# Low parts of the gate weights: a negating copy on ACT and an adding transfer instead of a subtraction on VectorE

## The diff under test

In the fast steps ACT writes the negated raw weights, rounded to fp32r, into `w_lo[1]` right after it has written `w_hi[1]`. GpSimd then issues a transfer that reads the same half of the weights from HBM again and adds it to `w_lo[1]`. The subtraction on DVE is gone. PE waits for the transfer's semaphore, and SyncE loads the next weights into `w_raw[1]` once ACT has read it for the second time.

```diff
+            def split_gate(layer, i, half):     # GpSimd
+                step, at_half = step_of(layer, i), slice(half * UNIT_HALF, (half + 1) * UNIT_HALF)
+                pool.wait_ge(gate_negated, 2 * step + half + 1)
+                pool.dma_start(w_lo[1][:, at_half], w_up[2 * (i + UP_STEPS * layer) + 1][:, at_half], accum_op=ADD).then_inc(gate_split[half], 16)
...
+            for i in range(PLAIN, UP_STEPS):    # GpSimd, ahead of split_late of the layer
+                for half in range(2):
+                    split_gate(0, i, half)
...
                 nc.scalar.activation(w_hi[1][:, at_half], w_raw[1][:, at_half], ACT.Copy).then_inc(gate_rounded, 1)
+                nc.scalar.activation(w_lo[1][:, at_half], w_raw[1][:, at_half], ACT.Copy, scale=-1.0).then_inc(gate_negated, 1)
...
-            def split_gate(layer, i, half):     # DVE, called at three places of a step
-                at_half = slice(half * UNIT_HALF, (half + 1) * UNIT_HALF)
-                dve.wait_ge(gate_rounded, 2 * step_of(layer, i) + half + 1)
-                V.tensor_tensor(w_lo[1][:, at_half], w_raw[1][:, at_half], as_f32(w_hi[1][:, at_half]), SUB).then_inc(gate_split, 1)
...
                 if k % KH == 0:                 # PE, chunks 0 and 4
-                    pe.wait_ge(gate_split, 2 * step + k // KH + 1)
+                    pe.wait_ge(gate_split[k // KH], 16 * (step + 1))
```

More of the change, by code:

```diff
@@ L317, in build @@
         op_rounded, op_split, product_done = sem("op_rounded"), sem("op_split"), sem("product_done")
-        gate_rounded, gate_split, gate_done = sem("gate_rounded"), sem("gate_split"), sem("gate_done")
+        gate_rounded, gate_negated, gate_split, gate_done = sem("gate_rounded"), sem("gate_negated"), sems("gate_split"), sem("gate_done")
         first_copied, second_copied, fifth_copied, low_copied = sem("first_copied"), sem("second_copied"), sem("fifth_copied"), sem("low_copied")
@@ L452, in _ @@
                         else:
-                            sp.wait_ge(gate_split, 2 * before - 1)
+                            sp.wait_ge(gate_negated, 2 * before - 1)
                         sp.dma_start(w_raw[u][:, 0:UNIT_HALF], w_up[source + u][:, 0:UNIT_HALF]).then_inc(near_loaded[u], 16)
@@ L458, in _ @@
                         elif i > PLAIN:
-                            sp.wait_ge(gate_split, 2 * before)
+                            sp.wait_ge(gate_negated, 2 * before)
                         sp.dma_start(w_raw[u][:, UNIT_HALF:UNIT], w_up[source + u][:, UNIT_HALF:UNIT]).then_inc(far_loaded[u], 16)
@@ L463, in _ @@
                 sp.dma_start(w_raw[0][:, 0:DOWN_UNIT], w_down[2 * DOWN_STEPS * layer]).then_inc(raw_loaded[0], 16)
-                sp.wait_ge(gate_split, 2 * FAST * (layer + 1))
+                sp.wait_ge(gate_negated, 2 * FAST * (layer + 1))
                 sp.dma_start(w_raw[1][:, 0:DOWN_UNIT], w_down[1 + 2 * DOWN_STEPS * layer]).then_inc(raw_loaded[1], 16)
@@ L591, in _ @@
             nc.gpsimd.tensor_tensor(band_first[:, :, 0:START], as_f32(plain[:, :, P:P + START]), as_f32(starts), ADD).then_inc(first_rounded, 1)
+            for i in range(PLAIN, UP_STEPS):
+                for half in range(2):
+                    split_gate(1, i, half)
             for c in range(LATE):
@@ L1272, in plain_step @@
                     split_unit(1, m + i + 1, UNIT)
-                else:
-                    split_gate(layer, PLAIN, 0)
                 for t in range(2 if i < EARLY // 2 else 0):
@@ L1308, in behind_gate @@
                     split_mixed(layer, 4)
-                if i == PLAIN - 1:
-                    split_gate(layer, PLAIN, 1)
             def scale_h(layer, first, last):
@@ L1387, in fast_step @@
                     use_gate(layer, i - 1, 0)
-                    split_gate(layer, i, 1)
                     use_gate(layer, i - 1, 1)
@@ L1406, in fast_step @@
                     split_op(layer, i + 1, 5)
-                    split_gate(layer, i + 1, 0)
                 conv_rest(layer, i, 0)
```

## The computation

```python
D_FF = 2816
def conv_ffn(h, w_up, w_dw, b_dw, w_down):
    up = jnp.einsum("bsd,df->bsf", h, w_up)            # 1024 -> 2 * 2816, float32
    act, gate = up[..., :D_FF], up[..., D_FF:]
    act = causal_dwconv(act, w_dw, b_dw)               # width 3
    return jnp.einsum("bsf,fd->bsd", jax.nn.silu(act) * gate, w_down)
...
for i in range(2):
    x = x + mixer_i(rmsnorm(x, norm_mix[i]))
    x = x + conv_ffn(rmsnorm(x, norm_ffn[i]), w_up[i], w_dw[i], b_dw[i], w_down[i])
```

## Where the time went without the edit

| | before |
|---|---|
| time, median of 3 runs | 929.28 us (929.25 to 929.65) |
| the profiled execution, its own time | 928.98 us |
| its span | 927.2 us |
| PE busy | 916.2 us (99%) |
| PE weight loads busy | 791.6 us (85%) |
| DVE busy | 613.3 us (66%) |
| ACT busy | 430.2 us (46%) |
| GpSimd (POOL) busy | 139.2 us (15%) |
| chain that ended last, PE's share | 97% |
| moved by DMA | 90.03 MB, mean 97 GB/s |
| DMA queue q1: share of the time of 16 engines | 28.2% for 88.72 MB |

### One profiled run, no edit

The page is one execution under the profiler, slowest core; times in us unless marked ns, Lnnn a source line. Parts: engine busy times, 40 slices in busy tenths (PEclk is TensorE's granted clock), DMA queues, the critical chain, the costliest instruction groups (busy, mean ns, idle before and its releaser), DMA issues.

```text
span 927.2 us, 13912 instructions
## 1 busy us (share of the span) xinstructions
PE 916.2 (99%) x5532; PEld 791.6 (85%) x5532; DVE 613.3 (66%) x819; ACT 430.2 (46%) x645; POOL 139.2 (15%) x110
## 2 busy tenths in 40 slices
PE   8999999999999999999999999999999999999997
PEld 7888898888889999988888898888999999888887
DVE  6999986579986666756343468899676666633333
ACT  7653566456444445563222455563545445422330
POOL 0574834000000000056000020000000002800000
PEclk9999999999999999999999999999999999999999
DMA  7323030322223332212323341222222332222212
GB/s 262 116 91 115 9 110 21 117 91 92 69 87 117 93 136 91 92 63 94 125 68 118 112 136 52 95 105 68 92 92 99 125 123 80 94 89 98 93 63 91
DMA packets 22616, 90.03 MB, mean 97 GB/s; under 512 B 2976, under 2 KB 6304, under 8 KB 19104
## 3 DMA queue, kind: packets, MB, share of 16 engines
q1 hardware_dynamic: 21984, 88.72, 28.2%
q10 hardware_dynamic: 576, 0.52, 0.2%
HBM read 86.09 MB, written 2.10 MB: 95 GB/s over the span
## 4 chain that ended last, share of the span: by engine, by line
PE 97%; POOL 1%; DMA 1%; issue 0%; SPq 0%; ACT 0%; DVE 0%; DVEq 0%
PE bank L1530 18%; PE bank L1531 18%; PE bank L1532 18%; PE bank L1843 6%; PE bank L1844 6%; PE bank L1845 5%; PE bank L1823 5%; PE bank L1822 5%; PE bank L1821 5%; PE bank L1572 2%; PE bank L1590 1%; PE bank L1958 1%; DMA w_raw<-w_pw 1%; PE bank L1596 0%; PE bank L1926 0%; PE bank L1607 0%
## 5 line engine op out<-in xcount | busy, mean ns | idle before, releaser
L1043 DVE TENSOR_TENSOR w_lo<-w_raw,w_hi 128x1408 fp32r<-128x1408 f32 (+2 forms) x53 | 99.2, 1872 | 70.2 <-ACT w_hi L604 69.3
L1531 PE MATMUL bank<-u_lo,w_hi 128*128 128x512 f32 (+1 forms) x374 | 140.8, 377 | 0.0
L604 ACT ACTIVATE w_hi<-w_raw 128x1408 fp32r<-128x1408 f32 (+2 forms) x59 | 93.8, 1590 | 98.5 <-PE bank L1532 97.5
L480 POOL TENSOR_TENSOR u_lo<-u_sum,late_hi 128x512 fp32r<-128x512 f32 x32 | 52.1, 1670 | 488.3 <-ACT late_hi L909 488.3
L1530 PE MATMUL bank<-late_hi,w_hi 128*128 128x512 f32 (+1 forms) x272 | 102.6, 377 | 0.0
L1532 PE MATMUL bank<-late_hi,w_lo 128*128 128x512 f32 (+1 forms) x272 | 102.4, 377 | 0.0
L1530 PE MATMUL bank<-f_hi,w_hi 128*128 128x512 f32 x240 | 94.0, 392 | 0.0
L1532 PE MATMUL bank<-f_hi,w_lo 128*128 128x512 f32 x240 | 93.4, 389 | 0.0
L1531 PE MATMUL bank<-f_lo,w_hi 128*128 128x512 f32 x240 | 93.4, 389 | 0.0
L1843 PE MATMUL bank<-as_is,w_hi 128*128 128x512 f32 x224 | 88.3, 394 | 0.0
L1844 PE MATMUL bank<-as_is,w_hi 128*128 128x512 f32 x224 | 88.2, 394 | 0.0
(11 more groups left out here) (262 smaller groups left out, 2178.3 us busy)
## 6 DMA issues: line engine op xcount, KB each, us to landing
w_raw<-w_up SPq DMA_DIRECT2D x56, 512.0 KB, 4.4
w_raw<-w_down SPq DMA_DIRECT2D x32, 704.0 KB, 4.0
w_raw<-w_up SPq DMA_DIRECT2D x16, 1024.0 KB, 4.9
w_raw<-w_pw SPq DMA_DIRECT2D x11, 1024.0 KB, 5.1
x_res<-x SPq DMA_DIRECT2D x3, 512.0 KB, 7.2
out<-out_sb SPq DMA_DIRECT2D x12, 128.0 KB, 2.1
w_raw<-w_pw SPq DMA_DIRECT2D x4, 256.0 KB, 7.0
gathered<-stage SPq DMA_DIRECT2D x32, 32.0 KB, 2.3
```

The costliest lines, as they stand in the source:

```text
L604: nc.scalar.activation(w_hi[s][:, 0:columns], w_raw[s][:, 0:columns], ACT.Copy).then_inc(w_rounded[s], 1)
L1043: V.tensor_tensor(w_lo[s][:, 0:columns], w_raw[s][:, 0:columns], as_f32(w_hi[s][:, 0:columns]), SUB).then_inc(w_split[s], 1)
L1531: M.matmul(dst, a, lo, start=False, stop=False)
```

## Expected

The prediction took TensorE (PE) to bound the fast steps, with freed DVE time worth nothing. One stall of about 6.4 us per layer, 13 us together, added to 929.3 us gave 942 us, range 936 to 962.

## Timing with the edit

The kernel now needs 2.5% more time.

| | before | after |
|---|---|---|
| time, median | 929.26 us (929.18 to 929.65) | 953.11 us (952.5 to 954.03) |
| ratio | | 1.0246, 95% interval 1.0215 to 1.0277 |
| span of the profiled execution | 927.2 us | 950.7 us |
| PE busy | 916.2 us (99%) | 922.1 us (97%) |
| DVE busy | 613.3 us | 581.4 us |

A forecast was written before the change was run, and what follows sets the result against it.

The forecast's parts named there:

- The DVE time that the change frees buys nothing: Fast steps: the 28 subtractions of about 1.2 us taken from DVE are off the path and buy nothing by themselves.
- No slack in the first fast step of a layer: First fast step: ACT may start rounding only after the last plain product, at 271.52; PE stalls once in each layer.
- The transfer takes 5.5 to 9 us, likeliest 7, so each stall is 6.4 us and the sum 13 us: First fast step: low part stands at 280.5 instead of 274.1, so PE stalls about 6.4 us per layer, 13 together.
- The later steps have 8 us of slack for the first half, enough for 7 us: Later fast steps: half 0 negated by about 350.4, chunk 0 at about 358.5; a 10 us transfer would lose 2 us each.
- Nothing gives the stall back: After the first fast step of each layer: nothing later gives the 6.4 us stall back, since PE is full.

## Review

### Why the prediction was right in kind and short in size

**What caused the 23.85 us.** In the first fast step of each layer the low parts of the first half of the gate weights come too late. PE stood still for 8.9 and 8.6 us (17.5 us), ran at half clock for some microseconds behind each wait (4.4 us lost), and lost 1.3 us at two waits for a delayed copy of ACT. With the subtraction put back on VectorE in those two steps alone, and the other 24 of 28 halves left as changed, the kernel took 930.52 us against 929.96 before, ratio 1.0009 (0.9999 to 1.0019).

- *The DVE time that the change frees buys nothing.* Right for PE: DVE was busy for 32 us less, and the fast steps, 144.9 us in each layer before, took 146.9 and 148.7 us. PE had no wait in them that could go away.
- *No slack in the first fast step of a layer, since ACT may not write the tile before the last plain product ends; one stall per layer.* Right: PE waited for the transfer twice in the whole execution.
- *The transfer takes 5.5 to 9 us, likeliest 7, so each stall is 6.4 us and the sum 13 us.* This is the term that was mis-sized. The transfer took 9.16 and 8.98 us, at the upper end of that range, and the stalls 8.9 and 8.6 us. Without loads beside it, it takes 5.7 us: with the next two loads of raw weights held back until it had landed, PE waited 5.4 and 5.2 us, and the kernel took 945.76 us. The rest, 3.4 us in the first layer, came from those two loads, for which the estimate had no term. The first of them waits for VectorE, which was now free sooner, so they were issued at 273.51 instead of 275.71, just ahead of the transfer at 273.75. So the freed DVE time, which the prediction took as worth nothing, let a competitor out 2.2 us earlier. What the loads would have cost at their old time, no run shows. The second half's transfer on the same queue, also in flight, cost nothing: with it held back too, the kernel took 945.47 us.
- *The later steps have 8 us of slack for the first half, enough for 7 us.* Right: there the first halves landed after 5.5 to 5.8 us, and no later step waited for a transfer. The second halves took up to 8.5 us, within their longer slack.
- *Left out: the clock.* The sum had no term for it. In the first layer the granted clock was at 1.00 from 274.5 to 277.0, while PE stood, at 0.51 from 277.0 to 283.0 and at 0.50 from 283.0 to 287.0, when PE worked again; matmuls of 512 columns started 0.42 us apart instead of 0.24. That cost 2.0 us in the first layer and 2.4 us in the second. With PE kept busy by idle matmuls for 7.75 us of the wait the clock stayed at 1.00, and the fast steps of the second layer took 145.2 us instead of 148.7. The whole kernel then took 951.32 us, 21.4 us more than the kernel before instead of 23.85, a gain that the intervals of the two ratios do not set apart; the first layer fell 2.7 us behind at four waits for ACT.
- *Nothing gives the stall back.* Right: the fast steps behind it were not shorter, and from the down projection of the first layer to the fast steps of the second it was 229.6 us before and after.

The sum with the measured sizes: 12.8 us of stalls as forecast, 4.7 us for the longer stalls (17.5 - 12.8), 4.4 us for the clock and 1.3 us at the waits for ACT give 23.2 us of the 23.5 us in the span. That 953.11 us lies inside the range of 936 to 962 us is in part luck: with the longest transfer that the prediction allowed, 9 us, its own sum gives about 946 us, and what filled the rest was the clock and ACT, which it did not name.

### What to carry to other kernels

Where an operation moves from an engine to a transfer, look for the one place where its result is needed at once, often the first step of a stage, and leave the old way there: here 4 of 28 halves held the whole loss. Ask what the relieved engine will do with its time: if it releases loads, they go out earlier and share the DMA engines with the transfer that is awaited. To a stall of TensorE add the stretch at half clock behind it: here stalls of 5.2 to 8.9 us were each followed by one that cost 1.8 to 2.5 us.

### What the runs showed of the hardware that was not expected

- A transfer of 512 KB from HBM that adds to a tile in SBUF took 5.5 to 5.8 us from issue to landing where no load ran beside it, and on average 2.95 us of all 16 DMA engines, against 1.6 us for a plain load: about 177 GB/s against 328. The Trainium skill, DMA: Bandwidth & Descriptors, section Anatomy of one DMA — SWDGE (gpsimd) path, fits a DMA by a fixed 2.0 us plus its bytes at 436 GB/s; an estimate from that fit is 3.2 us for 512 KB, and for a transfer that adds the measured 5.7 us decides.
- Two plain loads on SyncE's queue, issued 0.24 us ahead, delayed such a transfer by 3.4 us, about their own time on the engines, while a second adding transfer behind it on its own queue delayed it by nothing that the records show (5.75 against 5.71 us). A load issued 3.5 to 3.8 us behind such a transfer, in the last step of each layer, cost it nothing (5.6 us); where between the two the cost ends, no run shows.
